# Two transformer layers on eight cores: the output projection of a prompt tile moves into the attention, value products go ahead of transposes, four k tiles go ahead of v, and the input stage is turned through eight PSUM banks

**Profile.** The page is one execution under the profiler, slowest core; times in us unless marked ns, Lnnn a source line. Parts: engine busy times, 40 slices in busy tenths (PEclk is TensorE's granted clock), DMA queues, the critical chain, the costliest instruction groups (busy, mean ns, idle before and its releaser), DMA issues.

```text
span 1095.2 us, 14499 instructions; the slowest of 8 cores (994.7 to 1095.2 us)
## 1 busy us (share of the span) xinstructions
PE 769.5 (70%) x4712; PEld 422.8 (39%) x4712; DVE 524.3 (48%) x1128; ACT 443.6 (41%) x895; POOL 74.4 (7%) x89
## 2 busy tenths in 40 slices
PE   0258976978536689778794457886964958678575
PEld 0034433564323344335652323434433433433442
DVE  0275749441365747395423467334024664320458
ACT  1234673223632445342236424474351337534313
POOL 1110011001000000110001000000010000000000
PEclk9999998999657879898995568788976969988678
DMA  6994597385700015774677000253470016356003
GB/s 123 235 205 65 61 105 98 39 158 97 112 1 1 0 21 70 90 91 54 121 134 116 1 1 1 40 65 92 58 116 0 1 42 157 75 96 96 1 20 135
DMA packets 108395, 81.95 MB, mean 75 GB/s; under 512 B 4024, under 2 KB 103002, under 8 KB 108314
## 3 DMA queue, kind: packets, MB, share of 16 engines
q0 software_dynamic: 87440, 48.50, 35.4%
q1 hardware_dynamic: 20874, 32.44, 8.6%
HBM read 108.46 MB, written 20.97 MB: 118 GB/s over the span
## 4 chain that ended last, share of the span: by engine, by line
PE 48%; DVE 20%; DMA 15%; ACT 8%; issue 7%; DVEq 1%; ACTq 0%; POOLq 0%; POOL 0%; SPq 0%
PE pball L842 11%; PE pball L1025 10%; PE pball L687 8%; PE pball L983 5%; DMA sb_wbuf<-ev_w_in 4%; DMA sb_wbuf<-w_mod 4%; DMA ndk<-sb_ring 3%; DMA sb_wbuf<-od_w_in 2%; DMA ndv<-sb_ring 2%; PE pball L994 2%; DVE sb_ring L2030 2%; DVE sb_region L1613 2%; PE pball L810 2%; DVE sb_region L1833 2%; PE pball L974 2%
## 5 line engine op out<-in xcount | busy, mean ns | idle before, releaser
L842 PE MATMUL pball<-sb_hT,sb_wbuf 128*128 128x512 bf16 x768 | 177.1, 387 | 9.0 <-DVE sb_region L1906 3.1
L687 PE MATMUL pball<-sb_hT,sb_wbuf 128*128 128x512 bf16 x512 | 121.8, 396 | 14.3 <-DMA sb_wbuf<-ev_w_in 7.8
L1025 PE MATMUL pball<-sb_hT,sb_ybuf 128*128 128x512 bf16 x512 | 118.7, 397 | 4.6 <-DVE sb_ybuf L2047 2.5
L842 PEld LDWEIGHTS pball<-sb_hT,sb_wbuf 128*128 128x128 bf16 x768 | 75.8, 100 | 104.9 <-issue 20.4
L931 PE MATMUL pball<-sb_wbuf,sb_hT 128*128 128x256 bf16 x768 | 95.5, 279 | 14.7 <-DMA sb_wbuf<-od_w_in 5.6
L2002 DVE COPY sb_small<-pball 128x6 f32<-128x6 f32 x32 | 5.3, 165 | 193.7 <-PE pball L983 193.7
L994 PE MATMUL pball<-sb_ident_b,sb_ring 128*128 128x128 bf16 x192 | 22.8, 280 | 105.5 <-DVE sb_ring L2040 67.3
L1522 ACT ACTIVATE sb_region<-pball 128x1024 bf16<-128x1024 f32 x64 | 63.9, 1023 | 52.6 <-PE pball L974 52.5
L931 PEld LDWEIGHTS pball<-sb_wbuf,sb_hT 128*128 128x128 bf16 x768 | 74.1, 100 | 27.9 <-issue 18.0
L1323 ACT ACTIVATE sb_region<-sb_x 128x1024 bf16<-128x1024 f32 x32 | 33.8, 1057 | 117.4 <-DVE sb_x L2090 117.4
L687 PEld LDWEIGHTS pball<-sb_hT,sb_wbuf 128*128 128x128 bf16 x512 | 50.4, 101 | 78.2 <-issue 27.9
(11 more groups left out here) (146 smaller groups left out, 1070.9 us busy)
## 6 DMA issues: line engine op xcount, KB each, us to landing
sb_wbuf<-ev_w_in POOLq DMA_DIRECT2D x32, 512.0 KB, 7.8
sb_wbuf<-od_w_in POOLq DMA_DIRECT2D x20, 512.0 KB, 6.1
sb_x<-xp SPq DMA_DIRECT2D x16, 512.0 KB, 13.1
y_p<-sb_x SPq DMA_DIRECT2D x16, 512.0 KB, 2.8
sb_wbuf<-w_mod POOLq DMA_DIRECT2D x8, 512.0 KB, 8.5
sb_modw<-w_mod POOLq DMA_DIRECT2D x8, 512.0 KB, 6.5
sb_ring<-w_mod POOLq DMA_DIRECT2D x8, 512.0 KB, 6.7
ndk<-sb_ring SPq DMA_DIRECT2D x32, 128.0 KB, 4.5
```

The costliest lines, as they stand in the source:

```text
L687: mm = te.matmul(pb[b], wb[:, kc, c2 * 128:(c2 + 1) * 128], hT[:, kc, tb * 512:(tb + 1) * 512], start=(kc == 0), stop=(kc == 7))
L842: mm = te.matmul(pb[b], wb[:, kc, c2 * 128:(c2 + 1) * 128], hT[:, kc, tb * 512:(tb + 1) * 512], start=(kc == 0), stop=(kc == 7))
L1025: mm = te.matmul(pb[b], ybuf[:, kc, t * 128:(t + 1) * 128], hT[:, kc, half * 512:(half + 1) * 512], start=(kc == 0), stop=(kc == 7))
```

**Timings so far.**

| what | us |
|---|---|
| median of 3 runs (range) | 1100.82 (1095.84 to 1104.97) |
| the profiled execution, its own time | 1096.83 |
| its slowest core, core 7 (prompts), span | 1095.2 |
| prompts cores 1, 3, 5, 7, spans | 1094.3, 1088.3, 1093.6, 1095.2 |
| latents cores 0, 2, 4, 6, spans | 1002.2, 1000.5, 1003.0, 994.7 |
| busy on core 7: TensorE, VectorE, ScalarE | 769.5, 524.3, 443.6 |

**Task.**

```python
# every layer: x <- x + gate * mixer(RMSNorm(x) * (1 + scale) + shift)
def even_mixer(h, ...):                       # layer 0
    hy_u, hy_g, q, k, v, df_g = split(h @ w_in)
    y_a = long convolution branch (Hyena) * silu(hy_g)                 # 512 channels
    s = einsum('bqhmd,bkhmd->bhmqk', q, k) * DF_DK ** -0.5; p = softmax(s)
    o = einsum('bhqk,bkhd->bqhd', p[:, :, 0] - lam * p[:, :, 1], v)   # 4 heads of 128
    y_b = rms_norm(o, subln_g) * (1 - lam_init) * silu(df_g)
    return concatenate([y_a, y_b]) @ w_out, (k, v)
def odd_mixer(h, ...):                        # layer 1
    q, k, v, g = split(h @ w_in)              # 8 query heads, 2 kv heads of 128
    q, k = rms_norm(q, q_g), rms_norm(k, k_g)
    return (softmax(q k^T * GQ_DH ** -0.5) v * silu(g)) @ w_out, (k, v)
# after layer 1: y = rms_norm(x, final_g)
```

**Modification.** What is different for the prompts (g is P or Q):

- `wout` as a stage of its own is gone. Its matmuls (now `product`), VectorE's two operations on each half (now `residual`) and ScalarE's statistics (now `next_stats`) are called from `walk_units` as items W, R and N. A tile's projection comes one unit after its transposes in layer 1 (`lag` 1) and two in layer 0 (`lag` 2), its first half after T, its second after the next score step.
- W uses banks 2 and 3. The scores keep one pair, banks 0 and 1: a score step now waits for the exponential of the step just before it.
- V of a unit now comes ahead of T of an earlier unit.
- In layer 1 the tiles of k and v are made in the order k0 k1 k2 k3, v0 k4, v1 k5, v2 k6, v3 k7, v4 to v7, and the accumulators of all k tiles are cleared by one `memset` at the start of the stage.

For all cores: `ada` transposes token tile by token tile into eight banks, each of which holds one feature block; the eviction of a bank starts when its fourth tile is in. The second half of the tokens claims a bank when its eviction is done. The latents keep their walk and their `wout`.

```diff
@@ walk_units
-                    for j in range(2):
-                        yield "S", j, 0
+                    lag = 2 if self.l == 0 else 1
+                    norm = tile = None
+                    yield "S", 0, 0
                     for i in range(self.n + 2):
-                        if i + 2 < self.n:
-                            yield "S", i + 2, 0
+                        if i + 1 < self.n:
+                            yield "S", i + 1, 0
                         if norm is not None:
                             yield "F", norm, 3
                             norm = None
-                        if turn is not None:
-                            yield "F", turn, 2
-                            turn = None
+                        if tile is not None:
+                            yield "W", tile, 1
+                            yield "N", tile, 0
+                            tile = None
                         if i in ends_at:
                             u = ends_at[i]
                             yield "V", i, 0
+                            if u >= lag:
+                                yield "F", u - lag, 2
                             yield "F", u, 0
                             if self.l == 0:
                                 if u >= 1:
                                     yield "F", u - 1, 1
                                 norm = u
+                            if u >= lag:
+                                yield "F", u - lag, 4
+                            if u > lag:
+                                tile = u - lag - 1
+                                yield "W", tile, 0
+                                yield "R", tile, 0
...
+                    for v in range(u - lag + 1, u + 1):
+                        yield "F", v, 2
+                        for half in range(2):
+                            yield "W", v - 1, half
+                        yield "F", v, 4
+                        yield "R", v - 1, 0
+                        yield "N", v - 1, 0
+                    for half in range(2):
+                        yield "W", u, half
+                    yield "R", u, 0
+                    yield "N", u, 0
@@ ada, TensorE
+                    banks = [2, 3, 0, 1, 4, 5, 6, 7]
                     for half in range(2):
-                        pe.wait_ge("ada_dve", (g, l, "xn", 4 * half + 3))
-                        for j in range(8):
-                            b = transposes.next()
-                            claim(b)
-                            for t in range(4):
+                        for t in range(4):
+                            pe.wait_ge("ada_dve", (g, l, "xn", 4 * half + t))
+                            for j, b in enumerate(banks):
+                                if t == 0:
+                                    claim(b)
                                 mm = te.transpose(pbh[b][:, t * 128:(t + 1) * 128], ...)
@@ att, TensorE
+                    score_pairs = 2 if g == "S" else 1
...
+                        elif what == "W":
+                            product(g, l, i, stage, 2 + stage)
@@ a_groups
-                    kv = [x for n in range(8) for x in out if x[0] in "kv" and x[2] == n]
+                    k, v = [[x for x in out if x[0] == part] for part in "kv"]
+                    kv = k[:4] + [x for pair in zip(v, k[4:]) for x in pair] + v[4:]
@@ att, ScalarE and VectorE
+                        elif what == "N":
+                            next_stats(g, l, i, ring[1][:, 1024:2048], i - 1 if i else None)
+                        if what == "R":
+                            residual(g, l, i, tmp, before)
+                            if (g, l) == SEQ[-1]:
+                                late.add(lambda t=i: final(g, t))
+                            late.step()
@@ proj, VectorE, layer 1
+                        ve.memset(small[:], 0.0).then_inc(*done("proj_dve", (g, l, "zero")))
...
-                                ve.memset(rr[:, 0:2], 0.0).then_inc(*done("proj_dve", key + ("zero",)))
```

164 lines of the change are left out of this document (93 added, 71 removed).

**Effect.** The kernel now needs 8.7% less time.

The changed kernel takes 1000.3 us (median of four, 998.6 to 1007.8) against 1098.9 (median of four, 1095.8 to 1105.0) measured beside it: ratio 0.9126, 95% interval 0.9069 to 0.9183. The forecast was 1000. The profiled execution took 998.58. The first view is the list of cores: span in us, mean granted TensorE clock.

What follows compares the result with a forecast made beforehand. Prompts cores bound the kernel: 1095.2 - 77.7 (merge) - 15.4 (input stages) - 23 (k and v) = 979. Latents, 1003.0 - 7 = 996, become slowest; with 1.6 and 2.4 added the forecast is 1000 us, range 991 to 1020.

Steps and rivals of the forecast that it cites:

- The bound changes hands: Whole kernel: prompts cores fall from 1095.2 to 979 us, latents from 1003.0 to 996, so latents become the slowest.
- The merge: Attention with the output projection in it, prompts cores: minus 22.3 twice in layer 0, 15.9 and 17.2 in layer 1, together 77.7.
- the merged stage has no wait over about 2 us: Merged attention: TensorE never waits longer and is 70 to 80% busy, the ground for assuming a mostly higher clock.
- The rule on the clock: Merged stages: by the skill's rule all matmuls run at the higher level, about 14 us better for the prompts.
- PEclk 0.85 or more: Sign in the profile after: the granted TensorE clock expected in the merged stages; 0.6 to 0.7 would be wrong.
- The loop of layer 1: Merged attention: residual, statistics, exponential, next score and second projection half wait for each other, 6.95 us at the higher clock.
- TensorE's own sum of a unit: Merged attention: TensorE's work for one unit adds up to 6.2 us, below the bound in either layer.
- Input stage: Transposes into eight banks: prompts minus 15.4 us over four stages, latents minus 7, bounds minus 3 and minus 10.
- k and v: Layer 1, prompts: k ahead of v and one memset remove three stalls, minus 11.5 us twice, minus 23.
- rival 1: Prompts cores stay the slowest because the clock does not rise enough: time 1003 to 1025, 17%.
- Rivals 3 and 4: Merged stages stay at the lower clock, 1125 us, 2%; or the merge does not overlap, 1060 us, 3%.
- The share at the higher level: Merged stages: 80 to 85% of matmuls assumed at the higher clock; at 50% the merge gives minus 40.

Runs made afterwards that it cites:

- the experiment gives 72.9: Kernel before with the new input stage and new k and v order, without the output projection merged into the attention: 1061.5 us, ratio 0.965.
- the tail filled: Changed kernel with eight unused matmuls ahead of each of the last two transpose groups of the prompts' layer-0 attention: 1008.4 us, one execution.
- the added operation: Changed kernel with one unused VectorE multiplication more behind each take on the prompts cores: 1000.2 us, one execution.
- moving one member out of it: Changed kernel with a finished tile's row statistics issued behind the next exponential on the prompts cores: 999.1 us, ratio 0.907.
- minus 8.6 by the experiment: Changed kernel with the old input stage (two banks in turn, eight transposes behind one wait) on all cores: 1008.4 us, ratio 0.916.
- a second kernel: Changed kernel with latents filter windows loaded whole and ahead, prompts statistics behind the next exponential, and the same unused matmuls in the tail: 987.0 us, ratio 0.898.
- the kernel with the transposes ahead: Changed kernel with a finished unit's transposes put ahead of the next value products on TensorE again: 993.8 us, one execution.

**Why the prediction was right, and where not.**

- **The bound changes hands.** Right: prompts core 7 978.9 (979 predicted), longest latents core 996.9 (996), time of this execution 998.58 (997.6). That the numbers meet to 1 us is partly luck. One core of one execution scatters more than that (core 7 was at 967.3 to 987.9 in the four), and the 2.4 added for the median was read from executions that prompts cores had set.
- **The merge.** Predicted minus 77.7, measured on core 7 minus 22.0 and 16.7 (101.7 and 101.5 before, the second from the stretch 576.4 to 677.9), 21.6 and 17.4, together minus 77.7. The equality hides errors that cancel, and core 7 isn't typical. Over the four prompts cores of the same two executions the four stages give minus 18.3, 18.5, 19.9 and 17.1, together 73.8, and the experiment gives 72.9. So layer 0 was taken too short: 82.6 and 82.9 us in the mean and not 79.4, in P as in Q. The step that missed is "the merged stage has no wait over about 2 us": the tail has waits of 3.1 to 3.3 and of 2.4 to 2.7, some units one of 2.3 to 2.9, and the products behind them ran at the lower level. With the tail filled the stages take 79.9 and 80.2, so 2.7 of the 3.4 us lie there. Layer 1 P took 65.6 on core 7 (65.9 in the mean) and not 71.3: PEclk 0.92, near the lower bound of 64.6 that was given for the higher level throughout.
- **The rule on the clock.** The Trainium skill, "TensorE: Matmul & The Clock Gate", section "HAM oscillation — how this bites in real kernels", taken strictly, would have had all merged stages at the higher level. The rows show 0.83, 0.78, 0.92 and 0.86. Its mechanism is borne out by the filled tail: with the waits filled, the level stays up. Of the prediction's own signs "PEclk 0.85 or more" was missed in both stages of layer 0.
- **Units.** Layer 0 7.35 against 7.5, VectorE-bound, shown by the added operation; the difference lies in R, 2.8 (309.30 to 312.09) in place of 2.9. The loop of layer 1 6.89 against 6.95, shown by moving one member out of it. Wrong was the term for TensorE's own sum of a unit, 6.2: it is 5.67.
- **Input stage.** 12.0 against 13.2; with the gate blocks 10.95 (626.12 to 637.07, core 7) against 11.7. In sum prompts minus 17.7 against minus 15.4. Latents minus 8.6 by the experiment and minus 9.4 between the means of before and after (1003.5 to 994.1), against minus 7.
- **k and v.** 24.3 us, minus 10.6 against minus 11.5 for each group. The working left about 1.6 us of wait for the v weights and it was 2.18; the request for the gate weights came 16.95 us after the first k tile (16.6 predicted) and the gate rows 7.4 behind it (6.7 predicted). The prediction named both causes, and each is real by itself; it didn't split them, and the memset, told second, is the larger.
- **Rivals.** The slowest prompts core stayed under the slowest latents core by 13 us in the profiled execution, so rival 1 didn't come; but on average the longest prompts core is at 986.2, 14 below the longest latents one (1000.1), closer than the 17 of the sum (979 against 996). Rivals 3 and 4 are excluded by PEclk and by the unit times. The share at the higher level is what carried the sum, and it was an assumption; the prediction called the clock the unknown.

**What to carry to other kernels.**

Work moved into another stage is priced by the longest engine or the longest loop of the merged unit, whichever is more; a loop shows as equal waits that name each other in turn, and one member issued behind the instruction that it held up can break it. When two kinds of core run different programs, price them apart, count no gain of one beyond the other, and then shorten both at once. With scattering spans compare the mean of the longest core, not the longest of the means.

**What the runs showed of the hardware.**

In the changed kernel a TensorE that waited 2.4 to 3.3 us for VectorE in the tail of a stage fell to the lower level in seven of eight cases, and sixteen 128x512 products then took up to 6.3 us in place of 3.61. Eight unused matmuls (1.89 us) placed in each wait kept the level in eight of eight, and in eight of eight again in a second kernel. They cost nothing: these sixteen tails are as short (22.5 to 22.6 us) as the shortest without them. The waits alone don't decide it: one tail of the changed kernel kept the higher level with waits of 3.14 and 2.69 us, and four in the kernel with the transposes ahead with 2.6 and 2.7.
